# Two retention heads to each output-projection bank, squares summed ahead of the ones-matmul, and one broadcast matmul for each sample state

## The edit

The output projections of heads 0 and 1, and of heads 2 and 3, are each accumulated in one bank: 8 matmuls, then one addition to the residual instead of two of 4 matmuls each. Those of heads 0 and 1 run inside head 2's gate projection, block by block; those of heads 2 and 3 after head 3. The order of the weights in the ring and the span of head 3's chunk stream follow. For most norms, eight ones-matmuls over eight squared tiles become a running sum of the squares on GpSimd and one ones-matmul over the sum (in seven places; the norms ahead of the FFNs of the pooling layer's A half and of the retention layers, and the last two blocks of the final norm, stay as they are). A sample's state gets its outer product in another way: one matmul with a selector broadcasts the sample's v row to all partitions, two VectorE operations of 512 columns add it, scaled by k / gamma, and ScalarE multiplies the state by gamma ahead of the store; the masked copies of k are gone. Two of the three small scalar operations of GroupNorm beside the power move from VectorE to GpSimd.

```diff
@@ -503,12 +504,14 @@
                 win(0, 0)
                 win(0, 1)
                 for h in range(4):
+                    if h == 2:
+                        wl.append(('out', w_out[0], 4096))
+                        wl.append(('out', w_out[1], 4096))
                     win(h, 2)
-                    if h:
-                        wl.append(('out', w_out[h - 1], 4096))
                     if h < 3:
                         win(h + 1, 0)
                         win(h + 1, 1)
+                wl.append(('out', w_out[2], 4096))
                 wl.append(('out', w_out[3], 4096))
...
@@ -678,11 +681,29 @@
             dve(lambda h: h.reciprocal(out=r[:, 0:n], in_=r[:, 0:n]), [rk], [rk], 150 + 6.2 * n)
             return r, rk
-        def rms_stats(c0, n):
+        accA = (aff[:].rearrange("p a b -> p (a b)"), ['aff'])
+        accB = (SB("accb", [128, BW], F32), ['accb'])
+
+        def square_sum(T, c, c0, n, acc):
+
+            a, ak = acc[0][:, 0:n], acc[1]
+            if c == 0:
+                aact(a, T.f(c, c0, n), ACT.Square, T.fk(c, c0, n), ak)
+                return None
+            o, ok = square(T, c, c0, n, 'act', sqR.next())
+            if c < 7:
+                tt('pool', a, a, o, ALU.add, ak + ok, ak)
+                return None
+            return a, o, ak + ok
...
@@ -856,23 +877,20 @@
                 def sq_mm(lo):
                     def go():
-                        if lo == 0:
-                            box['ps'] = SX.take()
-                        pb, pk = box['ps']
-                        for c in range(lo, lo + 4):
-                            o, ok = box[c]
-                            mm(pb[:, 0:n], onesb[:], o, c == 0, c == 7, ['onesb'] + ok, [pk])
-                        if lo == 4:
-                            box['r'] = rms_root(pb, pk, n)
-                            SX.free()
+                        pb, pk = SX.take()
+                        o, ok = sqR.next()
+                        last_sum(box['x'], o[:, 0:n], [ok])
+                        mm(pb[:, 0:n], onesb[:], o[:, 0:n], True, True, ['onesb', ok], [pk])
+                        box['r'] = rms_root(pb, pk, n)
+                        SX.free()
                     return go
                 def sq(lo):
                     def go():
                         for c in range(lo, lo + 4):
-                            box[c] = square(B, c, c0, n, 'act', sqR.next())
+                            box['x'] = square_sum(B, c, c0, n, accB)
                     return go
-                steps.extend([sq(0), sq_mm(0), sq(4), sq_mm(4)])
+                steps.extend([sq(0), sq(4), sq_mm(4)])
...
@@ -1004,8 +1022,14 @@
...
                         wrel(g[2])
-        def norm_after(T, wcol, tag):
+        def norm_after(T, wcol, tag, acc=None):
             def after(m, b, c0, n):
+                if acc is not None:
+                    x = square_sum(T, m, c0, n, acc)
+                    if m == 7:
+                        last_sum(x, xn[:, 0, c0:c0 + n], xk(0, c0, n))
+                        norm_soon(T, wcol, b, c0, n, tag, [0])
+                    return
                 square(T, m, c0, n)
                 if m == 7:
...
@@ -1033,12 +1057,14 @@
             s, sk = stR.next()
             dve(lambda h: h.bn_stats(out=s[0:n, 0:6], in_=po[0:n, :]), [pok], [sk], 690)
             dve(lambda h: h.bn_aggr(out=s[0:n, 6:8], in_=s[0:n, 0:6]), [sk], [sk], 180)
-            dve(lambda h: h.tensor_scalar(out=s[0:n, 8:9], in0=s[0:n, 7:8], scalar1=EPS, scalar2=None, op0=ALU.add), [sk], [sk], 150)
+            P.op('pool', lambda h: h.tensor_scalar(out=s[0:n, 8:9], in0=s[0:n, 7:8], scalar1=EPS, scalar2=None, op0=ALU.add),
+                 reads=[sk], writes=[sk], cost=230)
             tt('pool', s[0:n, 8:9], s[0:n, 8:9], mhalf[0:n, 0:1], ALU.pow, [sk, 'mhalf'], [sk])
+            P.op('pool', lambda h: h.tensor_scalar(out=s[0:n, 9:10], in0=s[0:n, 6:7], scalar1=s[0:n, 8:9], scalar2=-1.0,
+                                                   op0=ALU.mult, op1=ALU.mult), reads=[sk], writes=[sk], cost=260)
             return s, sk
         def gn_on(po, pok, n, s, sk):
-            stt(s[0:n, 9:10], s[0:n, 6:7], -1.0, s[0:n, 8:9], ALU.mult, ALU.mult, [sk], [sk])
             on, onk = onR.next()
...
@@ -1157,22 +1183,25 @@
                             pcopy(gap, gS[:, h, :, :], [('gS', h)], gk)
                 S.main(8 * n, go)
-            def out_step(h, wv, wk, m, b, c0, n):
+            def out_step(h, wo, m, b, c0, n):
                 def go():
                     for t in range(8):
                         t0 = off + 128 * t
                         if t0 < c0 + n and c0 < t0 + 128:
-                            assert gated.get((h, t)), (h, t, b)
+                            assert gated.get((h, t)) and gated.get((h + 1, t)), (h, t, b)
                     bank = mainR.next()[0]
                     pb, pk = bank.take()
-                    for e4 in range(4):
-                        gap, gk = g_ap(h, e4, c0, n)
-                        mm(pb[:, 0:n], wv[:, e4, m * 128:(m + 1) * 128], gap, e4 == 0, e4 == 3, wk + gk, [pk])
+                    for i in range(2):
+                        wv = wo[i][0].rearrange("p (k n) -> p k n", k=4)
+                        for e4 in range(4):
+                            gap, gk = g_ap(h + i, e4, c0, n)
+                            mm(pb[:, 0:n], wv[:, e4, m * 128:(m + 1) * 128], gap, i == 0 and e4 == 0, i == 1 and e4 == 3,
+                               wo[i][1] + gk, [pk])
                     hadd(T, m, c0, n, pb, pk)
                     bank.free()
-                    if h == 3:
+                    if h == 2:
                         after(m, b, c0, n)
-                S.main(4 * n, go)
+                S.main(8 * n, go)
...
@@ -1268,16 +1297,18 @@
...
-                    acopy(kdS[h][0:32, :], ptb[0:32, :], [ptk], [('kdS', h)])
                     SX.free()
                     R, c_, _ = qt(h, 0)
                     q2 = R.bf(c_).rearrange("p (k n) -> p k n", k=2)[:, :, 0:16]
-                    acopy(qsf[:, h, :, :], q2, R.bk(c_, 0, 0, 16) + R.bk(c_, 1, 0, 16), [('qsf', h)])
+                    aact(qsf[:, h, :, :], q2, ACT.Copy, R.bk(c_, 0, 0, 16) + R.bk(c_, 1, 0, 16), [('qsf', h)], scale=gam[h])
+                    R, c_, _ = qt(h, 2)
+                    k2 = R.bf(c_).rearrange("p (k n) -> p k n", k=2)[:, :, 0:16]
+                    aact(ksf[:, h, :, :], k2, ACT.Copy, R.bk(c_, 0, 0, 16) + R.bk(c_, 1, 0, 16), [('ksf', h)], scale=1.0 / gam[h])
...
@@ -1332,48 +1363,42 @@
                 wrel(w0[2])
                 wrel(w1[2])
-            def main_g(h, with_out):
+            def out_block(h, wo, b):
+                for (bb, c0, n) in obl:
+                    if bb == b:
+                        for m in range(8):
+                            out_step(h, wo, m, b, c0, n)
+
+            def main_g(h):
+                wo = [wget('out'), wget('out')] if h == 2 else None
                 wg = wget('in')
                 wgv = wg[0].rearrange("p (k n) -> p k n", k=8)
-                gs = [(m, b, c0, n) for (b, c0, n) in qbl for m in range(4)]
-                outs = []
-                if with_out:
-                    wo = wget('out')
-                    wov = wo[0].rearrange("p (k n) -> p k n", k=4)
-                    outs = [(m, b, c0, n) for (b, c0, n) in obl for m in range(8)]
-                if h == 3:
-                    for x in gs:
-                        g_step(h, wgv, wg[1], *x)
-                    wrel(wg[2])
-                    for x in outs:
-                        out_step(h - 1, wov, wo[1], *x)
-                else:
-                    k = 0
-                    for i, x in enumerate(gs):
-                        g_step(h, wgv, wg[1], *x)
-                        for y in outs[2 * i:2 * i + 2]:
-                            out_step(h - 1, wov, wo[1], *y)
-                    wrel(wg[2])
-                if with_out:
-                    wrel(wo[2])
+                for (b, c0, n) in qbl:
+                    if wo:
+                        out_block(0, wo, b)
+                    for m in range(4):
+                        g_step(h, wgv, wg[1], m, b, c0, n)
+                if wo:
+                    wrel(wo[0][2])
+                    wrel(wo[1][2])
+                wrel(wg[2])
             main_qkv(0)
             gcost = 32 * sum(n for (_, _, n) in qbl)
             ocost = 32 * sum(n for (_, _, n) in obl)
             vcost = 32 * sum(n for (_, _, n) in qbl) + 8 * 8 * 512
             for h in range(4):
-                span = gcost + (ocost if h else 0) + (vcost if h < 3 else 0)
-                strm = S.add(chunk_steps(h), 0.97 * span)
-                main_g(h, h > 0)
+                span = gcost + (2 * ocost if h == 2 else 0) + (vcost if h < 3 else 0)
+                strm = S.add(chunk_steps(h), 0.97 * span if h < 3 else 2.2 * span)
+                main_g(h)
                 if h < 3:
                     main_qkv(h + 1)
```

(100 more changed lines are left out.)

## The computation

```python
def rmsnorm(x, g):                       # over the 1024 features, EPS = 1e-6
    ...
def ret_chunk(q, k, v, s0, log_g):       # S_t = gamma * S_{t-1} + k_t^T v_t ;  o_t = q_t S_t
    ...                                  # chunks of 128 tokens; gamma_h = 1 - 2^(-5-h)
def retention_mix(xn, pos, s0, log_g, w_in, gn_w, gn_b, w_out, chunked):
    q, k, v, g = jnp.split(xn @ w_in, [D_MODEL, 2 * D_MODEL, 4 * D_MODEL], axis=-1)
    q, k = rotary(q) * 256 ** -0.5, rotary(k)        # 4 heads, k 256 wide, v 512 wide
    o, s = (chunks of ret_chunk, or one token for the samples)
    on = (o - mean(o)) * rsqrt(var(o) + EPS) * gn_w + gn_b      # per token and head
    return (silu(g) * on) @ w_out, s                 # w_out: 2048 x 1024
def trunk(h, ...):
    h = h + pool_mix(rmsnorm(h));       h = h + swiglu(rmsnorm(h))   # layer 0, FFN width 2816
    h = h + retention_mix(rmsnorm(h));  h = h + swiglu(rmsnorm(h))   # layer 1
    return rmsnorm(h)
# prompt: 8 sequences of 16 meta tokens + 2048 tokens; sample: 128 single tokens, each with a
# carried state of 4 heads x 256 x 512 floats that is read, updated and returned
```

## The kernel as it stood

| | before |
|---|---|
| time, median of 3 runs (lowest to highest) | 1735.33 us (1734.45 to 1736.95) |
| profiled execution: time, span of the slowest core | 1733.19 us, 1731.6 us |
| spans of the eight cores | 1726.8 to 1731.6 us |
| mean granted TensorE clock, by core | 0.988 to 0.990 |
| busy: TensorE, VectorE, ScalarE, GpSimd | 96%, 57%, 34%, 23% of the span |

### One profiled run, no edit

The page is one execution under the profiler, slowest core; times in us unless marked ns, Lnnn a source line. Parts: engine busy times, 40 slices in busy tenths (PEclk is TensorE's granted clock), DMA queues, the critical chain, the costliest instruction groups (busy, mean ns, idle before and its releaser), DMA issues.

```text
span 1731.6 us, 32565 instructions; the slowest of 8 cores (1726.8 to 1731.6 us)
## 1 busy us (share of the span) xinstructions
PE 1657.4 (96%) x11128; PEld 1061.3 (61%) x11128; DVE 990.0 (57%) x1868; ACT 581.9 (34%) x1060; POOL 401.7 (23%) x578
## 2 busy tenths in 40 slices
PE   6899999999999979999999999999999997999996
PEld 5566666555565546666666666665565654566665
DVE  4732222857766888788383464356776778422226
ACT  3521012244443453422343432342533444220122
POOL 3000000146657511011000000003656562000000
PEclk9999999999999989999999999999999999999998
DMA  8515434242334377678967998854234441343422
GB/s 182 120 26 97 83 70 80 50 74 58 66 62 81 68 198 196 184 177 188 234 170 175 247 235 215 229 159 72 52 81 94 71 86 37 62 86 64 81 41 99
DMA packets 55744, 201.32 MB, mean 116 GB/s; under 512 B 6688, under 2 KB 21024, under 8 KB 45840
## 3 DMA queue, kind: packets, MB, share of 16 engines
q0 software_dynamic: 15840, 103.82, 35.9%
q1 hardware_dynamic: 39600, 95.07, 16.1%
q10 hardware_dynamic: 144, 0.35, 0.1%
HBM read 256.69 MB, written 47.25 MB: 176 GB/s over the span
## 4 chain that ended last, share of the span: by engine, by line
PE 91%; DVE 5%; issue 2%; ACT 1%; POOL 1%; DMA 0%; DVEq 0%; ACTq 0%; POOLq 0%
PE pb L585 80%; PE po L585 4%; PE psU L585 3%; PE sx L585 3%; DVE xn L597 1%; PE sx L589 1%; DVE rstd L678 1%; DVE hB L597 1%; DVE hA L594 1%; DVE hB L594 0%; DVE stt L1034 0%; DVE stt L597 0%; DVE aff L594 0%; DMA cf_sb<-cf 0%; POOL hC L594 0%
## 5 line engine op out<-in xcount | busy, mean ns | idle before, releaser
L585 PE MATMUL pb<-xn,wring 128*128 128x352 bf16 (+3 forms) x5856 | 897.4, 309 | 8.3 <-DVE hB L594 4.9
L585 PEld LDWEIGHTS pb<-xn,wring 128*128 128x128 bf16 x5856 | 568.5, 98 | 301.0 <-issue 9.3
L585 PE MATMUL pb<-hC,wring 128*128 128x352 bf16 (+4 forms) x2576 | 392.2, 306 | 16.1 <-DVE hB L594 10.6
L594 DVE TENSOR_TENSOR hC<-pb,sg 128x352 bf16<-128x352 f32 (+3 forms) x270 | 136.9, 508 | 379.3 <-PE pb L585 361.5
L585 PEld LDWEIGHTS pb<-hC,wring 128*128 128x128 bf16 x2576 | 246.3, 98 | 141.0 <-issue 22.5
L605 ACT ACTIVATE sg<-pb 128x352 bf16<-128x352 f32 (+3 forms) x270 | 121.5, 452 | 521.8 <-PE pb L585 502.5
L597 DVE SCALAR_TENSOR_TENSOR U<-U,psU 128x1024 f32<-128x1024 f32 x128 | 155.4, 1214 | 33.3 <-PE psU L585 16.0
L594 DVE TENSOR_TENSOR hB<-pb,hB 128x352 f32<-128x352 f32 (+4 forms) x200 | 96.3, 498 | 91.4 <-PE pb L585 87.8
L120 POOL DMA_DIRECT2D wring<-w_gu x44 | 24.4, 555 | 484.2 <-PE pb L585 423.7
L594 DVE TENSOR_TENSOR hA<-pb,hA 128x352 f32<-128x352 f32 (+1 forms) x192 | 95.4, 511 | 70.1 <-PE pb L585 68.6
L585 PE MATMUL pb<-wring,xn 128*128 128x512 bf16 (+1 forms) x544 | 128.8, 379 | 0.0
(11 more groups left out here) (136 smaller groups left out, 1533.5 us busy)
## 6 DMA issues: line engine op xcount, KB each, us to landing
wring<-w_gu POOLq DMA_DIRECT2D x44, 1024.0 KB, 11.2
U<-sret SPq DMA_DIRECT2D x64, 512.0 KB, 7.8
nrs<-U SPq DMA_DIRECT2D x64, 512.0 KB, 7.3
wring<-w_in POOLq DMA_DIRECT2D x24, 1024.0 KB, 10.7
wring<-w_d POOLq DMA_DIRECT2D x16, 768.0 KB, 10.2
wring<-w_d POOLq DMA_DIRECT2D x16, 640.0 KB, 10.7
wring<-w_out POOLq DMA_DIRECT2D x8, 1024.0 KB, 12.5
hA<-xT SPq DMA_DIRECT2D x2, 1408.0 KB, 13.0
```

The source lines that it names most:

```text
L585: return P.op('pe', lambda h: h.matmul(out, lhsT=lhsT, rhs=rhs, start=start, stop=stop), reads=reads, writes=writes, cost=passes * max(_fr ...
L594: return P.op(eng, lambda h: h.tensor_tensor(out=out, in0=a, in1=b, op=op), reads=reads, writes=writes, cost=cost)
```

## Timing with the edit

New time over old: 1.0028, so close to no change.

The changed kernel took 1740.86 us (median of 10 runs) beside 1735.07 us for the kernel before, a ratio of 1.0028 with a 95% interval of 1.0016 to 1.0040: a little slower, where 45 us of gain was forecast.

A forecast was written before the change was run, and what follows sets the result against it. The prediction took TensorE, busy 96% of the span, to bound the kernel nearly everywhere. From 1735.3 us it took 31 us of matmuls and 15 us of waits and added 1 us of costs: 1690 us, 8 times in 10 between 1677 and 1709.

The forecast's parts named there:

- 31 us of dropped matmuls: On TensorE: 17.4 us of ones-matmuls in the norms and 13.8 us of sample matmuls go away, all counted as gain.
- Both lie in stretches where TensorE is the limit, so I take all of it: Norms' squares and samples' states: their dropped matmuls, 17.4 and 13.8 us, were to shorten the kernel by the full 31 us.
- The 1 us allowed for the sums, the extra ScalarE pass and the weights: Net cost of GpSimd's running sums, a ScalarE pass per state, and late weights with three ring slots held at head 2.
- The samples' 13.8 us: Sample states: one of two 512-column matmuls goes for each of 64 states, 0.215 us each, 13.8 us gained.
- The 15 us at the ends of the retention layers: Two layer ends: 96 fewer VectorE residual additions and output work overlapping head 3's chunks regain 15 of 22.6 us TensorE idle.
- The strongest way to the other side: Heads 1 and 3 lose filling output work: some 25 us new idle per retention layer, about 1741 us; chance of slower 0.04.

## Looking back

### Why the prediction was wrong

The forecast was 1690 us, from 31 us of dropped matmuls (17.4 in the norms, 13.8 in the samples), 15 us of waits regained at the ends of the retention layers, and 1 us of cost. The measured time is 1740.9 us against 1735.1.

**The main cause is the running sums of squares on GpSimd.** With them alone undone, eight ones-matmuls a block again and all else as changed, the kernel took 1721.1 us, 0.8% under the kernel before. They turned a gain of 14 us into a loss of 5. In steps, each of 0.1% being 1.7 us:

| what the norms with sums do | ratio to before | 95% interval |
|---|---|---|
| eight ones-matmuls, no sums | 0.9918 | 0.9897 to 0.9939 |
| one tile's ones-matmul, nothing else (seven tiles left out) | 0.9885 | 0.9861 to 0.9910 |
| sums with six of seven additions cut to 16 columns, engines' order planned anew | 0.9931 | 0.9908 to 0.9955 |
| the same short additions, order as changed | 0.9952 | 0.9937 to 0.9966 |
| sums as changed | 1.0028 | 1.0016 to 1.0040 |

- **"Both lie in stretches where TensorE is the limit, so I take all of it" failed for the ones-matmuls.** Their unit price was right (0.15 us each, 17.4 us in all). Dropping them with nothing in their place gained some 6 us (second row; 11 at the most by the intervals). A busy share near 100% says that TensorE had something to do, not that the next step would be ready once that was gone: in A's FFN behind the retention layer TensorE then waited for gate activations, 3.7 us on the profiled core and 2.1 in the median of the cores, where with all eight it waited for none. What took the rest in each stretch stays open.
- **The 1 us allowed for the sums, the extra ScalarE pass and the weights was the largest error.** For the sums it was 0.9885 to 1.0028, some 25 us. Some 13 to 17 of it is the length of the additions (the two rows with short ones against the last). Much of that is not the sum's chain, its steps from squares to ones-matmul that wait for one another: as many additions that nobody reads, 0.93 us each where the sums' take 0.85, made the cores' median span 11 us longer (1713.8 to 1725.1 us, cores with a mean granted clock above 0.98).
- **What the additions hold up is VectorE.** Without sums eight of its normalizing operations, with both tensors in SBUF, took 4.06 us; beside GpSimd's additions they took 7.41 us, while residual additions, which read PSUM, took 522 ns beside GpSimd and 519 ns without. The Trainium skill, "GPSIMD Engine Reference", section 8 (Key points), says that GpSimd shares its SBUF interfaces with VectorE and contends with instructions that have two SBUF inputs; the traces agree, with 7.41 against 4.06 us. Behind them stood the residual additions that free PSUM banks, and TensorE's wait at that place was 9.32 us instead of 3.94. The largest single loss is A's FFN behind the retention layer, with B's pooling beside it: 220.1 us without sums, 226.9 with them, 226.9 with additions that nobody reads, 220.7 with short ones (medians of the cores), where TensorE waited 3.9 us with the sums, 5.4 with the unread additions and 0.1 without for a pooling step on VectorE.
- **The other 8 to 12 us come with the chain, even of short additions** (second row against the two with short additions; clear of the noise with the order as changed, intervals that just overlap with the new one). One place: from the end of the very first FFN to the retention layer TensorE's waits for residual additions rose from 0.6 us with one tile's ones-matmul to 3.4 with short sums (medians of the cores). Which step of the chain costs it isn't isolated. Planning the order anew for the short additions gave nothing measurable (0.9952 and 0.9931).
- **Some of the new waits were paid twice.** After a wait of 2.56 us TensorE ran at a granted clock of 0.50, its level of 1.2 GHz, and 16 matmuls took 4.15 instead of 2.55 us; after a wait of 1.54 us just before it had stayed at 1.00. Over the whole kernel the mean granted clock was 0.985 with the sums and 0.991 with one tile's ones-matmul and no sums, and TensorE's busy time 1630.7 and 1624.5 us for the same matmuls (medians of the cores). So busy time fell by 23.4 us on the profiled core where 31 us of matmuls had gone.
- **The samples' 13.8 us were half there.** The new path gained some 6 us (0.9952 to 0.9918). In the two FFN stretches that hold the samples it shows in full (227.9 to 220.1 and 218.9 to 213.0 us, medians of the cores, 6.9 us expected of each); the stretches around them gave some back, for reasons not isolated.
- **The 15 us at the ends of the retention layers were about 8 in the kernel's time.** With pairing and GroupNorm scalars alone the kernel took 1727.3 us, 0.9952. At the ends themselves the forecast was near: TensorE's idle time there fell from 11.4 and 12.8 us to 5.2 and 6.7, and the two layers became 5.0 and 6.0 us shorter (medians of the cores). The scalars, for which the forecast had no term, work against the pairing: with all else as changed, taking them back to VectorE gave 1734.8 instead of 1740.9 us, some 6 us. One place where it shows: three operations in a row on GpSimd (0.22, 0.57 and 0.26 us) stand before a chunk's bank is read out, and TensorE's waits for that bank were 7.4 us with them and 2.4 without.
- **The strongest way to the other side came to 1741 us, and so did the kernel, but by another road; that the number fits is luck.** It was to be the pairing, whose missing output work would leave TensorE idle at heads 1 and 3. With the pairing undone the kernel took 1742.8 us, no less.

The changed kernel is also slower only in its slowest core: its cores' median span is that of the kernel before (1730.9 and 1730.8 us), but they spread from 1723 to 1736 us in the profiled execution where they spread from 1727 to 1732.

### What to carry to other kernels

Matmuls that another engine's work replaces are worth at most what a run shows that only leaves them out; make that run first. Moving elementwise sums to GpSimd isn't free even where it is idle: here it held VectorE's operations on two SBUF tensors (7.41 instead of 4.06 us for eight), so look at what stands behind those in VectorE's queue, above all additions that free PSUM banks. A change of several parts should be timed part by part: here three of four parts gained 14 us together, though one of them cost some 6, and the fourth hid it.

### What the runs showed of the hardware that was not expected

Additions on GpSimd whose results no instruction reads made the cores of a kernel bound by TensorE 11 us slower, 0.7%, at least in part by way of VectorE (eight operations in 6.19 instead of 4.06 us). In a stretch that had run at a granted clock of 1.00 two waits of TensorE stood close together, of 1.54 and 2.56 us; after the first the clock stayed at 1.00, after the second it was 0.50 for some 3.3 us.
